# Two stages reordered: a key's projection in the recurrence's preparation, and the raw copy of each sparse-attention head

## The edit

In the recurrence's preparation the projection 12 goes ahead of the first half's sums of squares on TensorE. On ScalarE its copy and both halves' decays go ahead of the copies of the turned values, and the second half's squares go ahead of the identities. On VectorE its mixing and the second half's centred decays go ahead of the first half's floors, and the second half's raw keys ahead of the first half's decayed keys. In the sparse attention VectorE copies tile n raw before it scales tile n-1. The work itself is the same.

```diff
@@ rwkv_tensor @@
+    exhaust(rwkv_project_tensor(pe, K, LAST_KEY_FIRST[0:1], "banks"))
     norm_of_keys(0)
     turn("Vt", 0, lambda f: M.RKV[f][2], at("rw mix", 4), at("rw mix", 7))
-    exhaust(rwkv_project_tensor(pe, K, LAST_KEY_FIRST[0:2], "banks"))
+    exhaust(rwkv_project_tensor(pe, K, LAST_KEY_FIRST[1:2], "banks"))
     norm_of_keys(1)
     exhaust(rwkv_project_tensor(pe, K, LAST_KEY_FIRST[2:], "banks"))
     products(0)
@@ rwkv_scalar @@
     squared_keys(0)
+    decays(0)
+    exhaust(rwkv_project_scalar(act, K, LAST_KEY_FIRST[0:1]))
+    decays(1)
     turned("Vt", 0, M.Vt)
-    decays(0)
-    decays(1)
     one_over_norm(0)
+    squared_keys(1)
     identities(0)
-    exhaust(rwkv_project_scalar(act, K, LAST_KEY_FIRST[0:1]))
-    squared_keys(1)
     exhaust(rwkv_project_scalar(act, K, LAST_KEY_FIRST[1:2]))
     one_over_norm(1)
     exhaust(rwkv_project_scalar(act, K, LAST_KEY_FIRST[2:]))
@@ rwkv_vector @@
     summed_decays(0)
     centred_decays(0)
     summed_decays(1)
+    centred_decays(1)
+    exhaust(rwkv_project_vector(dve, K, LAST_KEY_FIRST[0:1]))
     floors_and_keys(0)
-    centred_decays(1)
     decayed_receptance(0)
+    raw_keys(1)
     decayed_keys(0)
-    exhaust(rwkv_project_vector(dve, K, LAST_KEY_FIRST[0:1]))
-    raw_keys(1)
     exhaust(rwkv_project_vector(dve, K, LAST_KEY_FIRST[1:2]))
     floors_and_keys(1)
     decayed_receptance(1)
@@ dsa_vector @@
     for n in range(8):
+        head_raw_vector(dve, K, M, n)
         if n:
             normed(n - 1)
-        head_raw_vector(dve, K, M, n)
         side.fill(DSA_FILL)
     normed(7)
```

## The program it belongs to

```python
# first block, RWKV mixer
xl = p_in + (shifted - p_in) * mu
r, k, v, xw, xa, xg = jnp.split(xl, RWKV_SPLITS, axis=-1)
w = -jax.nn.softplus(-(w0 + jnp.tanh(xw) @ w2)) - 0.5
decay = jnp.exp(-jnp.exp(w.astype(jnp.float32)))
a = jax.nn.sigmoid(a0 + xa @ a2)
...
kk = k * k_k.reshape(H, N).astype(jnp.float32)
kk = kk / jnp.maximum(jnp.sqrt(jnp.sum(kk * kk, axis=-1, keepdims=True)), 1e-12)
k = k * (1.0 + (a - 1.0) * k_a.reshape(H, N).astype(jnp.float32))
# ... a recurrence over the tokens with these
# second block
qa = rmsnorm_2(qa.reshape(bsz, s_len, A_HEADS, A_HEAD_DIM), q_norm_g[l])
ka = rmsnorm_2(ka.reshape(bsz, s_len, A_HEADS, A_HEAD_DIM), k_norm_g[l])
va = va.reshape(bsz, s_len, A_HEADS, A_HEAD_DIM)
o_a = dsa_attention(qa, ka, va, ...)   # index scores, top 128 of the keys, attention
```

## The kernel as it stood

| | us |
|---|---|
| median of 3 runs | 1748.15 (1746.96 to 1752.34) |
| the profiled execution's own time | 1747.92 |
| its span in the trace | 1746.1 |
| TensorE busy | 1656.5 (95%) |
| VectorE busy | 752.6 (43%) |
| ScalarE busy | 541.5 (31%) |
| share of the chain that ended last on TensorE | 90% |

### Its profile

One profiled execution on the slowest core, in us unless ns is written; L12 is line 12 of the kernel. 1 busy time (PEld: TensorE's weight loads), 2 busy tenths in 40 slices (PEclk: granted clock), 3 DMA queues, 4 the chain that ended last, 5 costly groups with the idle time before them and its releaser, 6 DMA issues.

```text
span 1746.1 us, 24943 instructions
## 1 busy us (share of the span) xinstructions
PE 1656.5 (95%) x10357; PEld 1067.2 (61%) x10359; DVE 752.6 (43%) x1468; ACT 541.5 (31%) x957; POOL 91.0 (5%) x103
## 2 busy tenths in 40 slices
PE   7989998799999998999999999899999959999997
PEld 5547555389856687888888886343744843333333
DVE  1135344663532335654654541394434542222225
ACT  1253233522331224542542422541433311111111
POOL 0000000000000000100100100000000020000003
PEclk9988998899999999999999999899999979999999
DMA  7630130010214151223223043101040469999976
GB/s 238 150 92 1 37 133 1 1 51 4 90 59 145 60 195 59 99 83 112 98 80 102 20 146 103 48 2 49 1 145 1 160 249 345 392 392 377 378 277 241
DMA packets 126937, 227.60 MB, mean 130 GB/s; under 512 B 26253, under 2 KB 79127, under 8 KB 122729
## 3 DMA queue, kind: packets, MB, share of 16 engines
q1 hardware_dynamic: 115068, 203.24, 33.2%
q0 software_dynamic: 5728, 12.63, 2.0%
q10 hardware_dynamic: 6028, 10.14, 1.6%
HBM read 266.84 MB, written 21.01 MB: 165 GB/s over the span
## 4 chain that ended last, share of the span: by engine, by line
PE 90%; DVE 4%; ACT 3%; issue 1%; DMA 1%; ACTq 1%; DVEq 0%; POOLq 0%
PE bank L382 18%; PE bank L387 10%; PE bank L389 10%; PE bank L388 10%; PE bank L3362 10%; PE bank L3385 5%; PE bank L1339 5%; PE bank L654 3%; PE bank L1512 3%; PE bank L631 2%; PE bank L644 2%; PE bank L2833 2%; PE bank L3343 1%; PE bank L1557 1%; PE bank L1454 1%
## 5 line engine op out<-in xcount | busy, mean ns | idle before, releaser
L382 PE MATMUL bank<-hT,w 128*128 128x512 f32 (+4 forms) x640 | 205.2, 479 | 9.6 <-DVE dsa_tmp L534 7.5
L387 PE MATMUL bank<-h_hi,cut 128*128 128x512 f32 x464 | 184.4, 398 | 3.5 <-DVE h_lo L450 3.5
L388 PE MATMUL bank<-h_lo,cut 128*128 128x512 f32 x464 | 181.5, 391 | 0.0
L389 PE MATMUL bank<-h_hi,cut 128*128 128x512 f32 x464 | 181.4, 391 | 0.0
L382 PEld LDWEIGHTS bank<-hT,w 128*128 128x128 f32 (+3 forms) x640 | 98.5, 180 | 107.8 <-issue 95.8
L1999 DVE TENSOR_TENSOR cut<-w,cut 128x1024 fp32r<-128x1024 f32 x94 | 110.6, 1221 | 30.6 <-ACT cut L1992 30.6
L1992 ACT ACTIVATE cut<-w 128x1024 fp32r<-128x1024 f32 x94 | 94.0, 1048 | 68.5 <-PE bank L389 65.0
L1339 PE MATMUL bank<-hT,w 128*128 128x512 f32 x224 | 102.6, 605 | 0.0
L387 PEld LDWEIGHTS bank<-h_hi,cut 128*128 128x128 f32 x464 | 87.7, 189 | 23.2 <-DVE h_lo L450 3.6
L388 PEld LDWEIGHTS bank<-h_lo,cut 128*128 128x128 f32 x464 | 87.6, 189 | 19.6 <-issue 1.7
L389 PEld LDWEIGHTS bank<-h_hi,cut 128*128 128x128 f32 x464 | 87.6, 189 | 18.3
(11 more groups left out here) (553 smaller groups left out, 2627.8 us busy)
## 6 DMA issues: line engine op xcount, KB each, us to landing
wd<-in_w_exp_down SPq DMA_DIRECT2D x48, 1024.0 KB
w<-in_w_exp_gate SPq DMA_DIRECT2D x48, 512.0 KB, 9.2
w<-in_w_exp_up SPq DMA_DIRECT2D x48, 512.0 KB, 10.8
w<-in_w_up SPq DMA_DIRECT2D x22, 1024.0 KB, 7.6
slot_out<-n_h ACTq DMA_DIRECT2D x22, 512.0 KB
w<-in_w_in SPq DMA_DIRECT2D x5, 2048.0 KB, 7.9
w<-in_w_in SPq DMA_DIRECT2D x9, 1024.0 KB, 8.9
w<-in_w_out SPq DMA_DIRECT2D x4, 2048.0 KB, 8.0
```

Of the source, the lines that this page charges most:

```text
L382: i = pe.matmul(out, lhs(k), rhs(k), start=(k == 0), stop=(k == n - 1))
L387: pe.matmul(out, lhsT[0], rhs[0], start=start, stop=False)
L388: pe.matmul(out, lhsT[0], rhs[1], start=False, stop=False)
L389: return pe.matmul(out, lhsT[1], rhs[0], start=False, stop=stop)
```

## Timing with the edit

The kernel now needs 1.4% less time.

| | before | after |
|---|---|---|
| median of 4 runs each, us | 1747.56 (1746.29 to 1752.34) | 1724.14 (1720.29 to 1725.53) |
| span of the profiled execution, us | 1746.1 | 1721.6 |
| TensorE busy, us | 1656.5 (95%) | 1652.3 (96%) |
| mean granted clock | 0.971 | 0.975 |

The ratio is 0.9858, with an interval of 0.9833 to 0.9882: 1.42% faster, 24.8 us by the ratio, 23.4 us by the medians.

A forecast was written before the change was run, and what follows sets the result against it. TensorE was taken as nearly always the last waited for, stopping twice for other engines. 14 us in the attention plus 11 us in the preparation made 25 us, 1.4%, most reaching the end: 1723 us, range 1716 to 1734.

The forecast's parts named there:

- The attention's term: Sparse attention's projection: copying raw before scaling the previous head removes 7.5 us idle and about 6.5 us of clock, 14 us.
- The preparation's term: Recurrence's preparation: products could start some 14 us sooner; ScalarE's tables and VectorE limit this, so 11 us should remain.
- The step that failed: Preparation on VectorE: masking copies begin near 340 us instead of 349.97; with about 2 us of slack, 11 us remain.
- The reason given for the preparation: Second pairs' keys came from the last key's late-mixed projection; moving it ahead of the sums gives TensorE work at once.
- The way to no gain that was named: Expert weights' stream sets a fixed end, VectorE's new queue eats the preparation's share: about 1747 us; within 0.3%: 0.03.

The follow-up runs named there:

- the first filler: Five idle products of 512 columns put into each of the three waits of the sparse attention's projection, against the kernel before: 1750.34 us against 1748.37 us, ratio 1.0018.

## Afterwards

### Why the prediction was right, and where its terms missed

It gave 1723 us (1716 to 1734), as 14 us in the sparse attention's projection and 11 us in the preparation of the recurrence. The kernel took 1724.14 us in place of 1747.56, in the middle of the range. The main cause is that TensorE, 95% busy and 90% of the chain that ended last, stopped waiting in two places and with that lost the low clock behind the waits. In the attention it had waited for a PSUM bank that VectorE's raw copy freed late, and in the preparation for the squares of the keys. In the two profiled executions each stage is 14.2 us shorter where it was changed. The sum met the time partly by luck, as two of its misses cancel.

**The attention's term was right in its stretch.** The prediction said that each of the tiles 2 to 4 (counted from 0) waits for the bank of the tile before it, as its raw copy stands behind a scaling on VectorE. It read 7.5 us of idle time and 6.5 us of clock, from three waits of 2.83, 2.40 and 2.28 us and three tiles of 10.21, 8.83 and 8.80 us in place of 7.13. After the change each takes 7.13 us, and from the start of tile 1 to the end of tile 4 it is 14.2 us less.
- That the wait is the reuse of one bank is shown. With VectorE's order left as it was and one bank skipped after every tile, so that the next tile falls on another, the waits went too, and the kernel was 11.5 us faster (1736.86 against 1748.37 us). With VectorE's new order in the attention alone it took 1737.16 us: 9.3 us by the ratio (6.3 to 12.2), so the whole time moved by less than the term.
- That the other half of the term is the clock, lowered by the waiting, is shown in the stretch. With two idle products put into each wait the tiles could start no sooner than their bank was free, and 0.92, 0.49 and 0.37 us of each wait were left. The tiles took 7.13, 7.13 and 7.11 us, and the stretch was 6.5 us shorter. In the whole time that run showed 0.1%, within its interval of no change, so these 6.5 us are read from the trace and not from the time.
- The slow tiles of before show two levels of the clock, 1.2 and 2.4 GHz: in tile 2 the mean granted clock was 0.50 of full speed from 1091 to 1096 us, with a weight load every 0.85 us, and 1.00 from 1096.9 on, with one every 0.43 us. Between 1090 and 1100 us it was 0.68 on the whole; with the waits filled it was 1.00 there. The Trainium skill, "TensorE: Matmul & The Clock Gate", section "Part 1: The HAM clock gate", says that the clock has two states, half and full rate, and that activity sets them. The trace agrees.
- The Trainium skill, "ScalarE: Activation LUTs", section "What ACT_TABLE_LOAD costs", gives about 1283 ns for a table load and 2.66 us for a whole switch, with a drain. The load is 1.28 us here; the drain does not show: the logarithm ended at 1086.87, the load ran from 1086.89, and the exponential began at 1088.18, 1.31 us in all. The measurement decides, and such a switch stood in the chain that held the bank.

**The preparation's term was too small.** The prediction let TensorE's products start some 14 us sooner (it was 14.8) and kept 11 us of that, since VectorE was to set the pace: its masking copies near 340 us instead of 349.97, and 2 us of slack for the second half's keys. (10 us sooner and 2 us of slack would make 12, not 11.) The copies did begin at 339.08 us. But the stretch shrank by 14.2 us, from 81.5 to 67.3 us. The step that failed is that VectorE's next stretch would last as long as before. In the kernel before, VectorE took 10.5 us from the first copy to the next half's keys, 1.5 us of it waiting for TensorE; with TensorE ahead of it, it took 8.4 us. The keys that the products need came at 351.1 us and the products began at 351.85, so the old 2.0 us of slack was down to 0.7 us, and not used up. VectorE is the next limit there, as a new wait of 0.42 us shows. The gain is what TensorE lost: waits of 8.75 and 2.88 us and 3.06 us of slow work behind the first of them, less the 0.42 us.

**The reason given for the preparation was only part of it.** The prediction named the late mixing of the last key on VectorE as what held up the second half, but put the gain on that key's projection, which goes ahead of the first sums on TensorE. With TensorE's order as before, and the new orders of ScalarE and VectorE alone, the wait shrank from 8.75 to 2.63 us, the preparation was already 8.6 us shorter, and the kernel took 1738.35 against 1747.25 us. Which of the moves on these two engines did it was not tried one by one. The projection ahead of the sums is worth the last 5.6 us, read from the trace. The whole reordering of the preparation, without that of the attention, took 1735.04 us against 1748.37.

**Not all reached the end.** 14.2 and 14.2 us make 28.4 us in place, and 24.8 us came out (the interval allows 20.6 to 29.2). The two profiles show where it went in these two executions: the first of the eight tiles in the attention's projection (tile 0) took 8.83 instead of 7.13 us, and 1.6 and 1.2 us were lost in the recurrence and in the merge and feed-forward; 0.5 us came back behind the tiles. Of the 1.6 us, 1.4 are in the turning of the recurrence's output, whose products took 311 ns each after the change:

```profile
L1607 PE MATMUL bank<-consts,rw_U x64: 218/311/313, 454.5 to 457.8; 64*64 64x64 f32 x64
```

and before it:

```profile
L1606 PE MATMUL bank<-consts,rw_U x64: 217/218/268, 468.7 to 470.6; 64*64 64x64 f32 x64
```

The granted clock was 0.69 from 455 to 460 us, where it had been 1.00 at the same work. Both the slow first tile (8.83 us) and the slow turning (311 ns) also stand in the kernel with the skipped bank alone, whose code up to there is that of before. So a low clock comes and goes between executions of the same code. Whether the change makes it likelier stays open: the turning took 311 ns in both traces that have the whole new preparation, and in one of the six others. The prediction counted no such loss. It met the time because this loss and the missing 3 us of the preparation cancel.

One trace of before is also a narrow base for the 14.2 us. The whole stretch of these eight tiles took 90.8, 90.5 and 89.1 us in the three traces with the old order and nothing put into the waits, and 78.3 and 76.6 us in the two with VectorE's new order; the preparation took 79.8 to 82.2 us (mean 81.0, five traces) with the old order and 67.3 and 67.4 us with the new one. By these means the two stages gave 12.7 and 13.6 us, 26.3 us together, which is closer to the 24.8 us of the whole time.

**The way to no gain that was named** was an expert stream that starts at a fixed moment, and VectorE's new queue eating up the preparation's share. From the last of the eight tiles to the end it took 586.3 us after and 586.8 us before: that stream moved with the rest. VectorE's new queue cost TensorE no more than the 0.42 us.

### What to carry to other kernels

When TensorE waits for a VectorE copy, ask which bank the copy frees and what stands ahead of it in VectorE's queue that does not need to: here one swapped pair of lines was worth 9.3 us and a skipped bank 11.5 us. Look for slow work behind a wait and count it with the wait: in the attention it was nearly as much again, in the preparation 3.1 us behind 8.75. When a feeding engine seems to set the new pace, subtract the time in which it was itself waiting before, since its own stretch shrinks too.

### What was not expected of the hardware

- Three short waits of TensorE cost nearly as much in clock (6.5 us) as in time (7.5 us): after 2.83, 2.40 and 2.28 us the next eight products (two records each) took 10.21, 8.83 and 8.80 instead of 7.13 us, and after 0.92, 0.49 and 0.37 us they did not slow down. But in the preparation a wait of 2.88 us ahead of the first half's sums, in the kernel before, and one of 2.63 us ahead of the second half's, in the kernel with TensorE's old order and the other engines' new ones, had nothing slow behind them (1.99 and 1.98 us for four records): the length of one wait alone does not tell.
- A float32 product of 512 columns takes about 0.9 us on TensorE at the full clock (4.56 us for five), twice what the first filler was sized by.
